# A decoder layer's input projection computed as seven half-block products instead of eight

**Profiler page.** How to read it: one execution, slowest core, us unless ns; L and a number is a source line. 1 busy time by engine, 2 the same in 40 slices (tenths; PEclk the granted TensorE clock), 3 DMA queues, 4 the chain that set the end, 5 groups by cost and what they waited for, 6 DMA issues and landing times. The chain is left out here.

```text
span 2864.1 us, 39445 instructions
## 1 busy us (share of the span) xinstructions
PE 2717.9 (95%) x14124; PEld 2351.9 (82%) x14124; DVE 1189.8 (42%) x2209; ACT 973.7 (34%) x2163; POOL 449.0 (16%) x330
## 2 busy tenths in 40 slices
PE   6999999999799799999989999989999987899997
PEld 5999999999777568888858888877888867788884
DVE  7311111111243355555564554554444433455552
ACT  6211111111155434444443443343333333233332
POOL 1010110101012211111111111111111110233331
PEclk9999999999999999999999999999999985999999
DMA  4232323322455431111131111131111116433330
GB/s 155 85 103 70 109 95 106 103 70 95 142 189 174 139 130 49 41 40 41 63 104 43 48 48 41 46 120 51 60 59 59 50 37 210 170 133 133 134 119 31
DMA packets 128411, 264.49 MB, mean 92 GB/s; under 512 B 14125, under 2 KB 81541, under 8 KB 126794
## 3 DMA queue, kind: packets, MB, share of 16 engines
q1 hardware_dynamic: 122138, 219.41, 23.3%
q10 hardware_dynamic: 6192, 44.01, 4.8%
HBM read 198.21 MB, written 109.19 MB: 107 GB/s over the span
## 5 line engine op out<-in xcount | busy, mean ns | idle before, releaser
L1070 PE MATMUL g_proj<-g_w_hi,g_ht_hi 128*128 128x512 f32 (+1 forms) x1224 | 509.2, 416 | 19.7 <-DVE g_w_lo L1385 19.4
L1072 PE MATMUL g_proj<-g_w_hi,g_ht_lo 128*128 128x512 f32 (+1 forms) x1224 | 485.5, 397 | 0.0
L1071 PE MATMUL g_proj<-g_w_lo,g_ht_hi 128*128 128x512 f32 (+1 forms) x1224 | 485.1, 396 | 0.0
L249 PE MATMUL a_pair<-a_ht_hi,a_w_hi 128*128 128x412 f32 (+1 forms) x1280 | 448.9, 351 | 2.0 <-DVE a_ht_lo L409 2.0
L251 PE MATMUL a_pair<-a_ht_hi,a_w_lo 128*128 128x412 f32 (+1 forms) x1280 | 448.1, 350 | 0.0
L250 PE MATMUL a_pair<-a_ht_lo,a_w_hi 128*128 128x412 f32 (+1 forms) x1280 | 448.0, 350 | 0.0
L1070 PEld LDWEIGHTS g_proj<-g_w_hi,g_ht_hi 128*128 128x128 f32 (+1 forms) x1224 | 223.5, 183 | 72.9 <-DVE g_w_lo L1385 14.2
L1072 PEld LDWEIGHTS g_proj<-g_w_hi,g_ht_lo 128*128 128x128 f32 (+1 forms) x1224 | 223.1, 182 | 64.1 <-issue 3.2
L1071 PEld LDWEIGHTS g_proj<-g_w_lo,g_ht_hi 128*128 128x128 f32 (+1 forms) x1224 | 224.1, 183 | 49.5 <-issue 2.4
L249 PEld LDWEIGHTS a_pair<-a_ht_hi,a_w_hi 128*128 128x128 f32 x1280 | 241.6, 189 | 3.0 <-DVE a_ht_lo L409 2.4
L250 PEld LDWEIGHTS a_pair<-a_ht_lo,a_w_hi 128*128 128x128 f32 x1280 | 241.4, 189 | 1.0
(11 more groups left out here) (222 smaller groups left out, 4924.6 us busy)
## 6 DMA issues: line engine op xcount, KB each, us to landing
out_cache_kv_g_sample<-cache_kv_g ACTq DMA_DIRECT2D x72, 410.0 KB, 3.5
scratch_partial<-g_part SPq DMA_DIRECT2D x48, 520.0 KB, 2.9
d_part<-scratch_partial SPq DMA_DIRECT2D x48, 520.0 KB, 4.6
g_tok<-scratch_hn_rows SPq DMA_DIRECT2D x48, 512.0 KB
a_w_raw<-a_w_in SPq DMA_DIRECT2D x32, 512.0 KB, 5.4
a_x<-x_prompt SPq DMA_DIRECT2D x16, 512.0 KB, 3.5
b_y_raw<-scratch_y_t SPq DMA_DIRECT2D x16, 512.0 KB, 4.3
b_x<-x_prompt SPq DMA_DIRECT2D x16, 512.0 KB
```

The source lines that it names most:

```text
L249: nc.tensor.matmul(out, hi, ht_hi[:, k, cols], start=(k == 0), stop=False)
L1070: nc.tensor.matmul(out, hi, w_hi[:, k, cols], start=(k == 0), stop=False)
L1071: nc.tensor.matmul(out, hi, w_lo[:, k, cols], start=False, stop=False)
L1072: last = nc.tensor.matmul(out, lo, w_hi[:, k, cols], start=False, stop=(k == KT - 1))
```

**Starting point.**

| | us |
|---|---|
| kernel before, median of 3 runs (lowest to highest) | 2865.52 (2865.38 to 2869.56) |
| the profiled execution: span | 2864.1 |
| TensorE matmuls busy in it | 2717.9 (95%) |
| VectorE / ScalarE / GpSimd busy in it | 1189.8 / 973.7 / 449.0 |
| first and last start of a matmul of the input projection (`a_pair`) | 29.8 and 769.5 |

**Reference program.**

```python
def conv_layer(x, past, g_pre, w_in, w_conv, w_out, g_post):
    T = x.shape[1]
    h = rms_norm(x, g_pre)                                    # (T, 1024)
    b_gate, c_gate, u_in, z = jnp.split(h @ w_in, 4, axis=-1) # w_in (1024, 4096)
    u = c_gate * u_in
    up = jnp.concatenate([past.astype(u.dtype), u], axis=1)
    y = b_gate * causal_short_conv(up, w_conv, T)             # three taps along the tokens
    out = (y * jax.nn.silu(z)) @ w_out
    return x + rms_norm(out, g_post), up[:, -(CONV_W - 1):]
```

**Modification.** The four products of a pair of gates with a pair of 128-token tiles are replaced by Strassen's scheme (in Winograd's form). The inner dimension is cut into two halves, the two gates of a pair (C with H, B with Z) are the two rows of blocks, and two token tiles the two columns. Seven products of half the inner dimension, on sums of weight blocks (`S1` to `S4`) and sums of token blocks (`T1` to `T4`), are accumulated in four kinds of PSUM banks and combined by VectorE. A "quad" does this for one pair of gates and 512 tokens: 84 matmuls of 256 columns (260 for the last tiles). The seven token operands, high and low, no longer fit in SBUF for all tokens, so the work goes in two sweeps over the weights, of 1024 tokens each; a block of a sweep is four quads, `(0,0), (0,1), (1,0), (1,1)` as (pair of gates, token half), or crossed, `(0,0), (1,0), (0,1), (1,1)`, in blocks 0, 7 and 8, in which the next token pairs are prepared. VectorE makes the weight sums, ScalarE the high parts and GpSimd the low parts of seven weight operands, and GpSimd mixes the token blocks. ScalarE scales the tokens, the gain is applied after the transpose, there is one transpose bank instead of two, and the inverse root is made by thirteen small VectorE operations. The other stages are as before.

```diff
...
+def inverse_root(dve, done, before, square_sum, mean, work, root):
+    nc = dve.bass
+    nc.vector.tensor_scalar(mean, square_sum, 1.0 / D, EPS, ALU.mult, ALU.add).then_inc(done, 1)
+    dve.wait_ge(done, before + 1)
+    nc.vector.tensor_scalar(work.bitcast(I32), mean.bitcast(I32), 1, None, ALU.logical_shift_right).then_inc(done, 1)
+    dve.wait_ge(done, before + 2)
+    nc.vector.tensor_scalar(root.bitcast(I32), work.bitcast(I32), -1.0, MAGIC, ALU.mult, ALU.add).then_inc(done, 1)
+    for step, offset in enumerate((-3.0, -12.0, -768.0)):
+        at = before + 3 + 3 * step
+        dve.wait_ge(done, at)
+        nc.vector.tensor_tensor(work, root, root, ALU.mult).then_inc(done, 1)
+        dve.wait_ge(done, at + 1)
+        nc.vector.tensor_tensor(work, work, mean, ALU.mult).then_inc(done, 1)
+        dve.wait_ge(done, at + 2)
+        nc.vector.scalar_tensor_tensor(out=root, in0=work, scalar=offset, in1=root, op0=ALU.add, op1=ALU.mult)\
+          .then_inc(done, 1)
+    dve.wait_ge(done, before + 12)
+    nc.vector.tensor_scalar(root, root, -1.0 / 8192.0, None, ALU.mult).then_inc(done, 1)
...
+    HK = KT // 2
+    GT = 4 * P
+    WIDE = 2 * P + NS // 2
+    GATES = ((1, 2), (0, 3))
+    SWEEPS = 2
+    BLOCKS = SWEEPS * NF
+    B11, B21, B22, T1, T4, T2, T3 = range(7)
+    A11, A12, A22, S1, S2, S3, S4 = range(7)
+    PRODUCTS = (("a", A11, B11, True), ("c", S2, T2, True), ("b", S1, T1, True), ("d", S3, T3, True),
+                ("a", A12, B21, False), ("d", A22, T4, False), ("b", S4, B22, False))
+    NORMAL = ((0, 0), (0, 1), (1, 0), (1, 1))
+    CROSSED = ((0, 0), (1, 0), (0, 1), (1, 1))
+    TURNS = 4
+    PAIRS = NT // 2
...
-        ht_hi = sb("a_ht_hi", [P, KT, TOK], F32R)
-        ht_lo = sb("a_ht_lo", [P, KT, TOK], F32R)
+        bt_hi = [sb(f"bt_hi{g}", [P, 7, HK, 2 * P if g == 0 else WIDE], F32R) for g in range(2)]
+        bt_lo = [sb(f"bt_lo{g}", [P, 7, HK, 2 * P if g == 0 else WIDE], F32R) for g in range(2)]
+        at_hi = [sb(f"at_hi{b}", [P, 7, HK, P], F32R) for b in range(2)]
+        at_lo = [sb("at_lo0", [P, 7, HK, P], F32R)]
...
+        bank = {name: [ps(f"{name}{b}") for b in range(2)] for name in "abd"}
+        bank["c"] = [ps("c")] * 2
+        tps = ps("tps")
...
+        CROSSED_BLOCKS = (0, NF - 1, NF)
+        PREPARED = {(0, 0): (2, 2, 3), (0, 1): (3, 3, None), (0, 2): (None, None, 4),
+                    (NF - 1, 0): (4, None, None), (NF - 1, 1): (None, 4, 5), (NF - 1, 2): (5, 5, 6),
+                    (NF - 1, 3): (6, 6, 7), (NF, 0): (7, 7, PAIRS), (NF, 1): (PAIRS, PAIRS, None)}
+        def crossed(b):
+            return isinstance(b, int) and b in CROSSED_BLOCKS
+        def prepared(b, k):
...
+        def prepares_weights(b, p, g):
+            at = 1 if crossed(b) and p == 1 else 0
+            return g == at and not (isinstance(b, int) and 2 * b + p + 1 >= 2 * BLOCKS)
+        def quads(b):
+            return [(4 * b + k, p, g) for k, (p, g) in enumerate(CROSSED if crossed(b) else NORMAL)]
...
+        def run_blocks(engine, body):
+            body(0, 0, 0)
+            with engine.Fori(1, NF - 1) as b:
+                body(b, 0, b)
+            body(NF - 1, 0, NF - 1)
+            body(NF, 1, 0)
+            with engine.Fori(NF + 1, BLOCKS - 1) as b:
+                body(b, 1, b - NF)
+            body(BLOCKS - 1, 1, NF - 1)
...
+        def mix(engine, ops, j):
+            n = HK * (P if j < PAIRS else NS // 2)
+            b11, b21, b22, b12 = (staged[:, o].rearrange("p k n -> p (k n)")[:, 0:n] for o in range(4))
+            t1, t4, t2, t3 = (mixed[:, o].rearrange("p k n -> p (k n)")[:, 0:n] for o in range(4))
+            engine.wait_ge(s_tr_free, 1 + TURNS * (j + 1) if j < PAIRS else STATE_TURN)
+            if j > 0:
+                engine.wait_ge(s_blo, 2 * j)
+            ops.tensor_tensor(t1, b12, b11, ALU.subtract).then_inc(s_mix, 1)
+            ops.tensor_tensor(t3, b22, b12, ALU.subtract).then_inc(s_mix, 1)
+            engine.wait_ge(s_mix, 4 * j + 1)
+            ops.tensor_tensor(t2, b22, t1, ALU.subtract).then_inc(s_mix, 1)
+            engine.wait_ge(s_mix, 4 * j + 3)
+            ops.tensor_tensor(t4, b21, t2, ALU.subtract).then_inc(s_mix, 1)
...
         @block.sync
+            def load_w(w, p, i):
+                if not isinstance(w, int) or w > 0:
+                    sp.wait_ge(s_const, 16)
+                    sp.wait_ge(s_sum, 4 * w)
+                    sp.wait_ge(s_const, 16)
+                    sp.wait_ge(s_wlo, 3 * w - 1)
+                for m, gate in reversed(list(enumerate(GATES[p]))):
+                    sp.dma_start(raw[:, m], w_view[:, :, gate, bass.ds(i * P, P)]).then_inc(s_raw, 16)
+            def load_x(j):
+                if j > 1:
+                    sp.wait_ge(s_tr, 1 + TURNS * (j if j > 2 else 1))
+                for h in range(2):
+                    t = 2 * j + h
+                    sp.dma_start(x_rows(j)[h][:], x_prompt[t * P:(t + 1) * P, :]).then_inc(s_x[j % 2][h], 16)
...
         @block.gpsimd
+            def weights_lo(w, slot):
+                for x, (src, ops) in enumerate(((raw[:, 0], slice(A11, A12 + 1)), (raw[:, 1, HK:KT], slice(A22, A22 + 1)),
+                                                (sums[:].rearrange("p o k n -> p (o k) n"), slice(S1, S4 + 1)))):
+                    pool.wait_ge(s_whi, 3 * w + x + 1)
+                    hi, lo = (t[slot][:, ops].rearrange("p o k n -> p (o k) n") for t in (at_hi, at_lo))
+                    nc.gpsimd.tensor_tensor(lo, src, hi.bitcast(F32), ALU.subtract).then_inc(s_wlo, 1)
+            def body(b):
+                for k, (n, p, g) in enumerate(quads(b)):
+                    turned = prepared(b, k)[0]
+                    if prepares_weights(b, p, g):
+                        weights_lo(2 * b + p + 1, 1 - p)
+                    if turned is not None:
+                        mix(pool, nc.gpsimd, turned)
...
         @block.tensor
+            def turn_tokens(j, x):
+                h, half = x // 2, x % 2
+                pe.wait_ge(s_xn, 2 * j + h + 1)
+                turn(1 + TURNS * j + x, x_rows(j)[h], [(HK * half + k) * P for k in range(HK)], P, P)
...
+            def quad(n, b, s, p, g, k):
+                tile = prepared(b, k)[0]
+                cols = width(s, g)
+                pe.wait_ge(s_wlo, 3 * (2 * b + p) + 3)
+                if isinstance(b, int) and b in (0, NF):
+                    pe.wait_ge(s_blo, 2 * (2 * (2 * s + g) + 2) if (s, g) != (1, 1) else 2 * (PAIRS + 1))
+                late = not isinstance(n, int) or n >= 2
+                for x, (name, a, t, fresh) in enumerate(PRODUCTS):
+                    if name == "a" and fresh and late:
+                        pe.wait_ge(s_a, n - 1)
+                    elif name == "c" and (not isinstance(n, int) or n >= 1):
+                        pe.wait_ge(s_u2, n)
+                    elif name == "b" and fresh and late:
+                        pe.wait_ge(s_c12, n - 1)
+                    elif name == "d" and fresh and late:
+                        pe.wait_ge(s_c21, n - 1)
+                    elif name == "a" and not fresh:
+                        pe.wait_ge(s_p1, n + 1)
+                    elif name == "d" and not fresh:
+                        pe.wait_ge(s_v, n + 1)
+                    elif name == "b" and not fresh:
+                        pe.wait_ge(s_p5, n + 1)
+                    out = bank[name][k % 2][:, 0:cols]
+                    for kk in range(HK):
+                        a_hi, a_lo = at_hi[p][:, a, kk, :], at_lo[p][:, a, kk, :]
+                        t_hi, t_lo = bt_hi[g][:, t, kk, 0:cols], bt_lo[g][:, t, kk, 0:cols]
+                        begin, end = fresh and kk == 0, kk == HK - 1
+                        nc.tensor.matmul(out, a_hi, t_hi, start=begin, stop=False, skip_group_check=True)
+                        nc.tensor.matmul(out, a_hi, t_lo, start=False, stop=False, skip_group_check=True)
+                        last = nc.tensor.matmul(out, a_lo, t_hi, start=False, stop=end, skip_group_check=True)
+                    last.then_inc(s_p, 1)
+                    if tile == PAIRS and x == 3:
+                        turn_sample()
+                    elif tile is not None and tile < PAIRS and 1 <= x <= 4:
+                        turn_tokens(tile, x - 1)
+            def body(b, s, i):
+                for k, (n, p, g) in enumerate(quads(b)):
+                    quad(n, b, s, p, g, k)
...
         @block.scalar
+            def squares(j):
+                n = P if j < PAIRS else NS
+                for h in range(2 if j < PAIRS else 1):
+                    act.wait_ge(s_x[j % 2][h], 16 * (j // 2 + 1))
+                    if j + h > 0:
+                        act.wait_ge(s_sumsq, 2 * j + h)
+                    if j >= 2:
+                        act.wait_ge(s_rstd, ROOT_STEPS * (j - 1))
+                    nc.scalar.activation(junk[0:n, :], x_rows(j)[h][0:n, :], ACT.Square,
```

(311 more changed lines are left out.)

436 lines of the change are left out of this document (147 added, 289 removed).

**Forecast.** TensorE was taken to bound the stage; -75 + 15 + 13 + 21 + 58 + 12 + 10 - 11 = +43 us gave 2908 us, 8 times in 10 between 2860 and 2942, with 0.80 for slower by over 0.2%.

**After the run.** Run time went up by 2.4%.

The changed kernel takes 2936.39 us (median of 4 runs, 2929.91 to 2940.4) against 2867.03 us (median of 4 runs of the kernel before, 2865.38 to 2869.56): 1.0237 times as long, 95% interval 1.0219 to 1.0255, or 69 us slower. The profiled execution took 2932.8 us, with a span of 2930.9 us.

A forecast was written before the change was run, and what follows sets the result against it.

The forecast's parts named there:

- The products: TensorE's matmuls in the stage: 5376 at 0.119 us each, 642 us instead of 717, 75 us less.
- The token chain in the crossed blocks: Preparing the next token pair in series with TensorE: waits of 6 to 11 us in five quads, 58 us in all.
- the two smaller ones that were forecast: Waits of 3 to 8 us for the next token pair's preparation in two more quads, within the 58 us.
- The handover of weights: Blocks 0, 7 and 8: weights used one quad after they are begun, six waits of 3 to 4 us, 21 us.
- The crossed blocks together: Blocks 0, 7 and 8: the forecast's separate terms for them, about 113 us in sum.
- transpose bank: Having a single bank for TensorE's transposes, counted together with VectorE's lateness: 12 us added.
- lower clock: TensorE's clock stays lower for a while after a gap: 10 us added, an estimate.
- The normal quads: Sixth product just misses VectorE's sum in some quads, behind a tail and four weight sums: 13 us in all.
- The start: First product waits for operand sums and 14 low-part subtractions of 0.68 us: 15 us later.
- The waits of the kernel before: Transposes and their waits between the old kernel's products cost 23 us, of which some 11 go.

**Why the prediction was right in its direction and missed some of its terms.**

The forecast was 2908 us, 43 us slower than before; measured were 2936 us, 69 us slower. The main cause is as forecast: the products got cheaper by 87 us, and the three crossed blocks, in which new tokens and new weights are prepared in series with the products, lose 116 us. With the token preparation taken out of them the kernel took 2861.4 us, 75 us less, and with the order of quads made normal as well 2839.0 us, another 22 less. That last kernel, which no longer prepares most of its tokens, is 28 us faster than the kernel before (2867.0).

- **The products: 75 us saved forecast, 87 measured.** Before, 3840 matmuls of some 411 columns, 0.187 us apart, took 717 us. A loss-free quad of 84 matmuls takes 9.84 us, 0.117 each, so 5376 take 630. The forecast's 0.119 us came from twelve matmuls of the attention stage, with transposes right behind them; 2 ns on 5376 are 11 us.
- **The token chain in the crossed blocks: right in its course, not as the only path.** Mixing, high parts, squares, root and scaling were put at 14 us in a row, with waits of 6 to 11 us in five quads. The five waits were 12.0, 7.7, 10.5, 10.9 and 7.6 us, and a sixth of 8.5 us, for the low parts of a pair just turned, stands for the two smaller ones that were forecast. With the normalisation alone left out the kernel took 2900.0 us, 36 less. But two of the five waits stayed as long (10.5 to 10.6 and 10.9 to 11.6 us): there VectorE's subtractions and weight sums kept the transpose bank full for as long.
- **The handover of weights: right.** In the crossed blocks a set of weights is used one quad after it is begun. Forecast were 21 us in six places; with all blocks in the normal order the kernel without token preparation took 22.4 us less.
- **The crossed blocks together: right in sum.** The terms for chain, handover, transpose bank, lower clock and turns came to about 113 us; 116 measured. Taking out the token preparation removed 77 us of them, where chain, bank, clock and turns were put at 92, and the normal order 23; 16 us stayed with both. The part put at 10 us for the lower clock was larger: starts that were late by less than 0.2 us add up to 21 us, at a mean granted clock of 0.83.
- **The normal quads: the step that failed.** Their loss was put at 13 us, from durations that VectorE shows when GpSimd is idle, as if the two engines did not meet. It was 45 us. A VectorE operation with both operands in SBUF stood still until GpSimd's instruction had ended. The last multiplication of a quad, 0.43 us by itself, took up to 4.05 us beside a low-part subtraction of 4.63 us, and the next quad's sixth product came 0.9 us late. The fourth weight sum, 0.69 us by itself, took 2.73 us beside another such subtraction in six blocks of the second sweep, and the sixth product behind it came 2.68 us late. With GpSimd's low parts cut into instructions of 256 columns the multiplication took 0.74 us and the sum 1.11, the normal blocks lost 15 us, and the whole kernel took 2918.1 us. It did not gain more because finer instructions kept GpSimd for 11.1 instead of 8.5 us per weight set, which lengthened TensorE's six waits for new weights in the crossed blocks from 16.2 to 31.8 us.
- **The start: 15 us forecast, 21 measured** (first product at 51.1 instead of 29.8 us). VectorE meets GpSimd there too: four VectorE subtractions, 2.5 us together by themselves, took 5.12 us beside a GpSimd instruction of 4.52 us. With GpSimd's work in instructions of 256 columns the first product started at 49.1 us. The rest of the 21 us was not tested apart.
- **The waits of the kernel before.** It had 23 us between its products beyond their own time, mostly transposes (turns) and their waits; the forecast let 11 of them go and kept 12 as turns in the new kernel. Counted by blocks all 23 go, and the new turns are in the 116 us.

The sum by the measured terms is -87 + 116 + 45 + 21 - 23 = +72 us at the end of the stage, 841.7 against 769.5 us; the stage behind it gives 5 back (194.5 instead of 199.8 us from its first to its last matmul), which makes the 67 us between the two profiled spans.

On the two engines' meeting, the Trainium skill (SBUF — State Buffer, section "SBUF: two separate sides") says that VectorE and GpSimd share one pair of SBUF ports as an exclusive lock, held for a whole instruction, which a VectorE operation with two SBUF inputs needs. The traces agree: 4.05 us beside one long instruction, 0.74 us with short ones, and no delay (0.42 us) for a VectorE operation with one operand in PSUM.

**What to carry to other kernels.**

A scheme that saves multiplications moves work to the other engines; price it where it lies in time, not by busy shares, since here VectorE's and GpSimd's shares of the whole span only rose from 42% and 16% to 54% and 23%, while three of sixteen blocks lost more than the products gained. Before trusting a duration from a trace, look at whether the engines that will now run together met in it: beside a long GpSimd instruction a VectorE operation that reads two SBUF operands took 4.05 us here instead of 0.43. Cutting the instruction is worth it where nothing waits for GpSimd (the normal blocks lost 30 us less), and a loss where something does (the crossed blocks lost 16 us more).

**What the runs showed of the hardware that was not expected.**

- While GpSimd worked in SBUF, even a VectorE copy of two columns within SBUF was held: 1.25 us in the changed kernel, and 0.71 us in the one with GpSimd's low parts in instructions of 256 columns, against 0.16 us elsewhere.

```profile
70.15 1.25 DVE L748 COPY a_halo<-a_u 128x2 f32<-128x2 f32 x1
```

```profile
635.38 0.71 DVE L752 COPY a_halo<-a_u 128x2 f32 x1
```

- GpSimd pays as well: its 256-column instructions had a median of 737 ns and took up to 1195 ns.
- TensorE's starts stayed further apart than 0.117 us for a while after waits of some microseconds, at a granted clock between the levels of 1.2 and 2.4 GHz on the mean (0.83 in the crossed blocks). In the three crossed blocks starts late by less than 0.2 us came to 21 us in the changed kernel, 11 without the normalisation, 12 without the token preparation and 7 with the normal order as well: a wait of TensorE cost more here than its length.
